# Attention put between the half steps of a triangular inverse, in one block with the delta rule

### What is the reference?

```python
def gated_delta_rule(q, k, v, g, beta, s0):          # chunks of DELTA_CHUNK tokens
    ...
    lower = jnp.where(strict, jnp.einsum('nbhid,nbhjd->nbhij', kb, kc) * decay, 0.0)
    tmat = lax.linalg.triangular_solve(lower + eye, jnp.broadcast_to(eye, lower.shape),
                                       left_side=True, lower=True, unit_diagonal=True)
    u = tmat @ (vc * bc[..., None])
    w = tmat @ (kb * jnp.exp(gcum)[..., None])
    ...
    S, o = lax.scan(step, s0.astype(jnp.float32), (qc, kc, u, w, qk, gcum))

def forgetting_attention(q, k_all, v_all, logf_all, past_len):
    ...
    s = jnp.einsum('bqhd,bkhd->bhqk', qi, k_all).astype(jnp.float32) * scale
    s = s + cqi[..., :, None] - ck[:, :, None, :]
    p = jax.nn.softmax(s, axis=-1)
    return jnp.einsum('bhqk,bkhd->bqhd', p.astype(v_all.dtype), v_all)

def trunk_layer(...):
    ...
    y_b = rmsnorm(o_d, p['norm_b_g'][l]) * jax.nn.silu(z_b...)
    mix = jnp.concatenate([y_a, y_b, y_c], axis=-1) @ p['w_out'][l]
    x = x + rmsnorm(mix, p['g_post_mix'][l])
    h = rmsnorm(x, p['g_pre_ffn'][l])
    f = (jax.nn.silu(h @ p['w_gate'][l]) * (h @ p['w_up'][l])) @ p['w_down'][l]
    x = x + rmsnorm(f, p['g_post_ffn'][l])
```

### What does the change do?

Delta rule and attention become one block, `mix_heads`. Pieces of attention are put by tables of step numbers (SCORES, TURNS, VALUES, FILLS) between the two half steps of the inverse on TensorE, and to match on ScalarE and VectorE. The inverse keeps two PSUM banks for the first product and one for the second; attention has two for the scores of one head at a time, one for the transposes, one for its output, one for the small products. Scores of two heads no longer run on two halves of the array at once, and there is one buffer of scored rows and one of turned ones. For units 1, 3 and 5 GpSimd makes the first level by two passes, in place of a copy on ScalarE and a predicated copy on VectorE. GpSimd weighs the sample's keys in four parts. All copies of turned scores go to ScalarE. Two biases are loaded at the start, the others as their buffer comes free. The weights' first four items are loaded behind the inverse. The norm of the delta output comes behind the recurrence. The matmuls that kept the clock before attention go.

```diff
+def mix_heads(nc, m):
...
+        inv = put("inv", of_blocks)
+        late = Place(nc, "dy", put.at, put.at + NMAT * HD * 4)
+        x = put("x", of_blocks)
...
+        inv_t = early("inv_t", of_blocks)
+        scored_rows = early("scored_rows", [P, SEQ])
+        pt = early("pt", [P, NC, P])
...
+        X_BANK, Z_BANK, TURN_BANK, SCORE_BANK, OUT_BANK, SIDE_BANK = 0, 2, 3, 4, 6, 7
+        GRAM_BANK = (0, 1, 2, 3, 6, 7)
+        out, bank = ps[:, OUT_BANK, 0:DW], ps[:, SIDE_BANK]
+        scores_out = ps[:, SCORE_BANK:SCORE_BANK + 2].rearrange("p b n -> p (b n)")
         half = lambda e: slice(e * HD, (e + 1) * HD)
...
+        SCORES = {5 * h - 2: h for h in range(1, H)}
+        EXPONENTS = {5 * h - 1: h for h in range(1, H)} | {0: 0}
+        TURNS = {5 * h + part: (h, part) for h in range(1, H) for part in range(2)} | {1: (0, 0), 2: (0, 1)}
+        VALUES = {5 * h + 2: h for h in range(1, H)} | {3: 0}
+        FILLS = {2: "q", 3: "v", 4: "ab", 5: "xs", 6: "dx", 9: "o", 15: "peak", 17: "top", 20: "den"}
...
+                for h in range(2):
                     load_bias(sp, m, h, m.bias[h], m.bias_in[h])
...
+                for h in range(2, H):
+                    sp.wait_ge(maxed, h - 1)
+                    load_bias(sp, m, h, m.bias[h], m.bias_in[h])
...
+                sp.wait_ge(maxed, H)
+                sp.wait_ge(pv_done, H)
+                sp.wait_ge(z_done, STEPS)
+                for n in range(PRELOADED):
+                    m.stream.load(sp, n)
+                sp.wait_ge(s_added, CHUNKS - 1)
+                for e in range(2):
+                    sp.dma_start(m.o_delta_p.rearrange("(i e) k v -> e k i v", e=2)[e], m.state[half(e)]).then_inc(stored, 16)
+                sp.wait_ge(stored, 16 * 5)
...
+                def first_terms(n):
+
+                    pool.wait_ge(lt_done, n + 1)
+                    pool.tensor_tensor(unit(inv_t, n), lt(n), table(MASKS).unsqueeze(1).broadcast_to([P, EACH, HD]),
+                                       ALU.mult).then_inc(first_added, 1)
+                    pool.wait_ge(first_added, n)
+                    pool.tensor_tensor(unit(inv_t, n), table(IDENT).unsqueeze(1).broadcast_to([P, EACH, HD]), unit(inv_t, n),
+                                       ALU.subtract).then_inc(first_added, 1)
+
+                first_terms(1)
+                mask_bias(0)
+                first_terms(3)
+                first_terms(5)
+                mask_bias(1)
...
+                for g in range(4):
+                    gather_keys(g)
...
+                pool.wait_ge(m.keys_in, 16 * NPAGE)
+                for part in range(4):
+                    weigh_keys(part)
...
+                def exponents(h):
+                    act.wait_ge(maxed, h + 1)
+                    act.activation(scored_rows[:], scored_rows[:], ACT.Exp, bias=neg_max[:, h:h + 1], scale=-1.0,
+                                   accum_out=total[:, h:h + 1]).then_inc(exp_done, 1)
+
+                def take_turned(h, part):
+                    act.wait_ge(turned, 2 * h + part + 1)
+                    if h >= 1:
+                        act.wait_ge(pv_done, h)
+                    act.copy(pt[:, 4 * part:4 * part + 4].rearrange("p b t -> p (b t)"), ps[:, TURN_BANK]).then_inc(pt_copied, 1)
...
                     act.wait_ge(x_done, k + 1)
-                    act.copy(columns(x, k % UNITS), ps[:, k % 4]).then_inc(x_copied, 1)
+                    act.copy(columns(x, k % UNITS), ps[:, X_BANK + k % 2]).then_inc(x_copied, 1)
+                    if k in TURNS:
+                        take_turned(*TURNS[k])
+                    if k in EXPONENTS:
+                        exponents(EXPONENTS[k])
+                    if FILLS.get(k) in ("q", "v", "ab", "xs", "o"):
+                        empty(FILLS[k])
...
+                act.wait_ge(o_copied, 2)
+                wait_emptied(act, "o")
+                act.activation(sq[:], y_delta, ACT.Square).then_inc(squared, 1)
+                root(act, small, eps_ready).then_inc(rooted, 1)
...
-                    dve.wait_ge(lt_done, n + 1)
-                    dve.wait_ge(started, n + 1)
-                    dve.copy_predicated(unit(inv_t, n), over(0), lt(n)).then_inc(masked, 1)
-                    dve.wait_ge(masked, n + 1)
+                    dve.tensor_tensor(lt(n), by_unit(GRAM_BANK[n]), lt(n), ALU.mult).then_inc(lt_done, 1)
+                    if n % 2 == 0:
+                        dve.wait_ge(lt_done, n + 1)
+                        dve.wait_ge(started, n // 2 + 1)
+                        dve.copy_predicated(unit(inv_t, n), over(0), lt(n)).then_inc(masked, 1)
+
+                def begin(n):
+
+                    if n % 2 == 0:
+                        dve.wait_ge(masked, n // 2 + 1)
+                    else:
+                        dve.wait_ge(first_added, n + 1)
                     dve.transpose(columns(inv, n), columns(inv_t, n)).then_inc(begun, 1)
...
                 def add_level(k):
...
                     dve.wait_ge(z_done, k + 1)
-                    dve.copy_predicated(unit(inv, k % UNITS), over(k // UNITS + 1), by_unit(4 + k % 4)).then_inc(t_added, 1)
+                    dve.copy_predicated(unit(inv, k % UNITS), over(k // UNITS + 1), by_unit(Z_BANK)).then_inc(t_added, 1)
 
...
+                def shift(h):
+
+                    dve.wait_ge(scores_done, h + 1)
+                    dve.wait_ge(bias_masked, h + 1)
+                    if h >= 1:
+                        dve.wait_ge(turned, 2 * h)
+                    dve.tensor_tensor_reduce(scored_rows[:], scores_out, m.bias[h][:], -SCALE, 3e38,
+                                             ALU.add, ALU.min, neg_max[:, h:h + 1]).then_inc(maxed, 1)
...
+                first_level(0)
+                begin(0)
+                first_level(1)
+                first_level(2)
+                begin(1)
+                begin(2)
+                shift(0)
+                first_level(3)
+                first_level(4)
+                begin(3)
+                begin(4)
+                first_level(5)
+                begin(5)
+                for k in range(1, STEPS + 1):
+                    add_level(k - 1)
+                    if k in SCORES:
+                        shift(SCORES[k])
+                    if k <= STEPS - UNITS:
+                        turn_level(k - 1)
+                    if FILLS.get(k) in ("dx", "peak", "top", "den"):
+                        empty(FILLS[k])
...
+                    if 11 <= k <= 14:
+                        sum_keys(k - 11)
...
+                dve.wait_ge(summed, 1)
+                step(dve.tensor_scalar(small[:, 0], ps[:, 6, 0:PAIRS * OWN], 1.0 / HD, RMS_EPS, ALU.mult, ALU.add))
+                dve.sem_inc(eps_ready, 1)
+                step(inverse_root(dve, step, small, rooted))
+                by_root = small[:, 1].rearrange("p (i t) -> p i t", i=PAIRS)
+                dve.scalar_tensor_tensor(out=y_delta, in0=y_delta, scalar=m.cols_b[:, NORM_B_G:NORM_B_G + 1], in1=by_root,
+                                         op0=ALU.mult, op1=ALU.mult).then_inc(normed, 1)
...
                     else:
                         pe.wait_ge(t_added, k - UNITS + 1)
-                    if k >= 4:
-                        pe.wait_ge(x_copied, k - 3)
+                    if k >= 2:
+                        pe.wait_ge(x_copied, k - 1)
                     for j in range(EACH):
                         for p in range(2):
-                            last = pe.matmul(ps[half(p), k % 4, j * HD:(j + 1) * HD], lt(n)[half(p), j], unit(inv, n)[half(p), j],
-                                             start=True, stop=True)
+                            last = pe.matmul(ps[half(p), X_BANK + k % 2, j * HD:(j + 1) * HD], lt(n)[half(p), j],
+                                             unit(inv, n)[half(p), j], start=True, stop=True)
                     last.then_inc(x_done, 1)
 
                 def t_times_x(k):
@@ -1424,15 +1744,109 @@
                     pe.wait_ge(x_copied, k + 1)
                     if k >= UNITS:
                         pe.wait_ge(t_turned, k - UNITS + 1)
-                    if k < 2:
-                        pe.wait_ge(lt_done, k + 5)
-                    if k >= 4:
-                        pe.wait_ge(t_added, k - 3)
+                    if k == 0:
+                        pe.wait_ge(lt_done, 3)
+                    else:
+                        pe.wait_ge(t_added, k)
                     for j in range(EACH):
                         for p in range(2):
-                            last = pe.matmul(ps[half(p), 4 + k % 4, j * HD:(j + 1) * HD], unit(inv_t, n)[half(p), j],
+                            last = pe.matmul(ps[half(p), Z_BANK, j * HD:(j + 1) * HD], unit(inv_t, n)[half(p), j],
                                              unit(x, n)[half(p), j], start=True, stop=True)
                     last.then_inc(z_done, 1)
+
+                def scores(h):
+
+                    if h >= 1:
+                        pe.wait_ge(maxed, h)
```

(129 more changed lines are left out.)

573 lines of the change are left out of this document (224 added, 349 removed).

### What did one profiled run look like?

How to read it: one execution, slowest core, us unless ns; L and a number is a source line. 1 busy time by engine, 2 the same in 40 slices (tenths; PEclk the granted TensorE clock), 3 DMA queues, 4 the chain that set the end, 5 groups by cost and what they waited for, 6 DMA issues and landing times. The chain is left out here.

```text
span 581.9 us, 13567 instructions; the slowest of 8 cores (574.7 to 581.9 us)
## 1 busy us (share of the span) xinstructions
PE 523.5 (90%) x5987; PEld 494.2 (85%) x5987; DVE 258.9 (44%) x548; ACT 168.2 (29%) x298; POOL 130.0 (22%) x111
## 2 busy tenths in 40 slices
PE   1999898799999799987999898779989999999993
PEld 1899597799998799886999887359987999999992
DVE  3864259545447760139777464263305310110114
ACT  4653443123314213673232243324012201000002
POOL 0360279211111382543121021650000000000000
PEclk9999996799999799958999999776569999999997
DMA  8681044111111524000333000950059999999300
GB/s 205 206 198 50 24 115 107 39 37 37 37 36 45 137 73 108 24 13 2 118 106 112 6 4 12 313 133 2 0 189 294 309 303 301 303 305 306 116 1 36
DMA packets 60274, 69.29 MB, mean 119 GB/s; under 512 B 6003, under 2 KB 52640, under 8 KB 60213
## 3 DMA queue, kind: packets, MB, share of 16 engines
q1 hardware_dynamic: 57611, 63.73, 36.8%
q0 software_dynamic: 2304, 4.22, 3.3%
q10 hardware_dynamic: 302, 0.49, 0.2%
HBM read 67.19 MB, written 1.31 MB: 118 GB/s over the span
## 5 line engine op out<-in xcount | busy, mean ns | idle before, releaser
L859 PE MATMUL pc_main<-h_hi,in_whi 128*128 128x342 f32 (+1 forms) x320 | 81.7, 329 | 11.2 <-POOL in_wlo L697 4.9
L859 PE MATMUL pc_main<-h_lo,in_whi 128*128 128x342 f32 (+1 forms) x320 | 79.8, 323 | 0.0
L859 PE MATMUL pc_main<-h_hi,in_wlo 128*128 128x342 f32 (+1 forms) x320 | 79.3, 321 | 0.0
L697 POOL TENSOR_TENSOR in_wlo<-in_raw,in_whi 128x1024 fp32r<-128x1024 f32 x21 | 54.6, 2605 | 107.9 <-ACT in_whi L872 107.8
L2069 PE MATMUL mf_ps<-mf_h,st_raw 128*128 128x129 f32 x672 | 76.7, 274 | 0.0
L2069 PEld LDWEIGHTS mf_ps<-mf_h,st_raw 128*128 128x128 f32 x672 | 75.8, 191 | 0.0
L859 PEld LDWEIGHTS pc_main<-h_hi,in_whi 128*128 128x128 f32 x320 | 60.5, 206 | 12.9 <-issue 6.8
L859 PEld LDWEIGHTS pc_main<-h_lo,in_whi 128*128 128x128 f32 x320 | 61.7, 207 | 0.2 <-issue 0.2
L859 PEld LDWEIGHTS pc_main<-h_hi,in_wlo 128*128 128x128 f32 x320 | 61.3, 206 | 0.0
L2057 PE MATMUL mf_ps<-mf_hid,st_raw 128*128 128x129 f32 x352 | 40.9, 275 | 0.0
L2057 PEld LDWEIGHTS mf_ps<-mf_hid,st_raw 128*128 128x128 f32 x352 | 40.1, 192 | 0.0
(11 more groups left out here) (410 smaller groups left out, 835.0 us busy)
## 6 DMA issues: line engine op xcount, KB each, us to landing
in_raw<-in_w_in SPq DMA_DIRECT2D x22, 512.0 KB, 4.4
st_raw<-in_w_gate SPq DMA_DIRECT2D x11, 1024.0 KB, 14.7
st_raw<-in_w_up SPq DMA_DIRECT2D x11, 1024.0 KB, 16.5
st_raw<-in_w_down SPq DMA_DIRECT2D x11, 1024.0 KB, 14.8
ld_x<-in_x_rows SPq DMA_DIRECT2D x8, 512.0 KB, 6.9
st_raw<-in_w_out SPq DMA_DIRECT2D x4, 1024.0 KB, 9.4
bias<-c_rows SPq DMA_DIRECT2D x6, 512.0 KB, 4.2
wv_raw<-in_w_in SPq DMA_DIRECT2D x8, 195.0 KB, 7.9
```

Of the source, the lines that this page charges most:

```text
L697: pool.tensor_tensor(ring.lo[s % ring.RAW][:], ring.raw[s % ring.RAW][:], ring.hi[s % ring.HIGH][:].bitcast(F32), ALU.subtract).then_inc(w ...
L859: last = pe.matmul(main[s % 2][:, g, 0:width], a[s % len(a)][:, k], c[:, k, cols], start=(k == 0 and n == 0), stop=(k == KD - 1 and n == 2))
```

### How fast was the old version?

| | |
|---|---|
| time, median of 3 runs | 588.71 us (587.76 to 589.09) |
| the profiled execution's own time | 583.67 us |
| its span on the slowest core (7) | 581.9 us; cores 574.7 to 581.9 |
| mean granted TensorE clock, core 7 | 0.914 |
| busy: TensorE matmul / VectorE / ScalarE / GpSimd | 523.5 / 258.9 / 168.2 / 130.0 us |
| inverse, TensorE matmuls | first at 263.8 us, last step's at 328.3 us |

### What happened to the run time?

Change in run time: +2.7%.

| | before | after |
|---|---|---|
| time, median | 588.9 us (587.76 to 591.49) | 606.92 us (603.47 to 622.34) |
| ratio to before | | 1.0271, 95% interval 1.0217 to 1.0325 |
| profiled span, by core | 574.7 to 581.9 us | 589.1 to 620.6 us |

What follows compares the result with a forecast made beforehand. The prediction took the inverse as bound by TensorE (28.11 of 28.50 us busy) and summed 588.7 - 63.4 + 37 + 8 + 10.5 = 580.8 us, taken as 580 us, range 570 to 590 us.

Steps and rivals of the forecast that it cites:

- the attention stage of 63.4 us: From the delta rule's last copy to the mix's first matmul; claimed to go away entirely, 63.4 us off the time.
- 37 us of TensorE work: Attention's matmuls moved between the inverse's half steps; about 34 us at full clock, unpaired scores, fewer clock-keeping matmuls: 37 us added.
- 8 us are lost to waits at its start and within it: In the inverse: VectorE and ScalarE delayed a step now and then, first updates held back at the start; 8 us for both.
- 10.5 us to the norm that now stands alone: Behind the last state: 7.0 us from root to POOL's product, some 3.5 us for square, sum and barrier.
- the two passes and the first reduction among the units: Start of the inverse: POOL's passes before every other unit and that reduction hold back first updates; part of 8 us.
- a delay "now and then": In the inverse, one bank for its product delays VectorE's reductions and ScalarE's exponents a step at times; part of 8 us.
- The rival named for the other side: In the inverse, one product bank and in-order queues stall TensorE 0.6 us in each of 30 steps; about 598 us; slower 0.15.

### Why was the prediction wrong?

The prediction was 580 us, 8 us faster, on this sum: the attention stage of 63.4 us goes, 37 us of TensorE work come into the inverse, 8 us are lost to waits at its start and within it, and 10.5 us to the norm that now stands alone. Measured were 606.9 us, 2.7% slower.

**What set the outcome: putting attention between the half steps lengthened the inverse from 64.6 to 123.1 us, by 58.5 us, for a stage of 58.8 us that it removed.** About 37.7 us of the growth are the work that was moved, and 20.8 us are lost time, which was forecast at 8. Nothing was gained there, and behind it 12.1 us of norm with its barrier, 3.8 us in the recurrence and 1.4 us ahead of the inverse came on top: -58.8 + 58.5 + 12.1 + 3.8 + 1.4 = +17.0 us.

- *TensorE's work was right.* 37 us were forecast at the upper clock; the pieces of attention take 37.7 us from start to start, the scores 1.91 us a head since two heads no longer run side by side.
- *The step that failed: 8 us for the start and for waits inside.* They cost 58.5 - 37.7 = 20.8 us. By estimate about 12 us of it are clock: TensorE ran at the lower of its two levels for 27.3 us of the inverse instead of 3.4, and half of the difference counts as lost. Up to 4.1 us are the start itself, where the second product comes 14.0 us after the first half step instead of 9.9; some of the moved work stands in it too, so these parts overlap. The rest is a step of the inverse of 2.01 us instead of 1.87 (4.2 us if all 30 steps were so) and short holes.
- *The largest single cause is GpSimd's part in the first level, the level that starts the inverse, and most of its price is the clock behind it.* GpSimd makes that level for every other unit by two passes. VectorE waited 5.0 us for the second passes, and its own predicated copy took 1.33 us beside GpSimd instead of 0.74. TensorE, with work for 7.88 of 13.70 us, then ran 17 us at clock 0.53 on core 0. With the first level of all units back on VectorE and ScalarE the inverse took 113.4 and 111.0 us in two trials instead of 123.1, and the stages up to the mix 169.1 and 166.2 us instead of 178.1. The span of the median core fell by some 8 us with it, from 598.0 to 599.4 us down to 589.5 to 591.9 us. With GpSimd's part and its waits left in, but six dummy matmuls in TensorE's idle time, the lower clock in the inverse went from 27.3 to 6.8 us and the inverse took 115.5 us: 7.6 us are the clock's. That kernel's whole time, 605.0 us once, was no better, as its slowest core kept 23.9 us at the lower clock.
- *The idle time was not carried on into the clock.* The prediction named both the two passes and the first reduction among the units, priced them at a part of 8 us, and gave no price to the clock behind them. The Trainium skill, in TensorE: Matmul & The Clock Gate (Part 1), says that the throttled state is the default and that activity releases it. The trace agrees that idle time went ahead of 0.53, and that with dummy matmuls in it the clock held at 1.00. It shows no such release for 17 us: the clock stayed at 0.53 while TensorE had a matmul in flight for 17.00 of 17.00 us, and here the measurement decides.
- *VectorE and GpSimd got in each other's way.* The copy of 1.33 us instead of 0.74 shows it. The Trainium skill, in SBUF — State Buffer (Who interferes with whom), says that a VectorE instruction with two inputs from SBUF and a GpSimd instruction that reads SBUF exclude each other for a whole instruction. The trace fits it in the main: GpSimd's pass ends at 267.85 us and the copy that was begun at 267.11 us ends 0.59 us later, and GpSimd's next pass, begun while the copy still ran, took 1.61 us where a later one took 1.26.
- *The single bank of the product carried the delay to TensorE.* The prediction had put a delay "now and then" for it into the same 8 us. Before the change the second product began ahead of VectorE's first update; now it waits until that update has emptied the bank, 2.82 us on core 0 and 1.6 to 3.1 us on the eight cores. With the first level back on VectorE and the same single bank the wait was 0.9 us at most, so the bank costs little once VectorE is not late. A kernel with more banks and GpSimd's part left in was not tried.
- *The norm was about right.* 10.5 us were forecast, 12.1 us measured, barrier included; without the norm the stretch is 4.1 us, so 8.0 us are its own. It was known and in the sum.
- *The recurrence was thought untouched and costs 3.8 us.* The first weights now stream into it at up to 430 GB/s, and TensorE shows holes in which it waits for nothing of the program. The prediction had no term for it. With the load moved behind the recurrence it took 32.8 us on the median core, as before. Moving it did not help in sum, since the store of the state then waited behind the weights (16.3 us to the mix instead of 12.1).
- *The stage removed was read too long.* 63.4 us is the attention of the slowest core; the median core had 58.8 us. That alone took 4.6 us off the forecast.
- *The rival named for the other side* was stalls at most steps through the single bank of the product, with the clock falling, and 598 us. Its 598 us lies nearer to the measured time, but by another way. The clock fell, but stalls at most steps did not occur: on core 0 TensorE waited 3.7 us in all for VectorE's updates, 2.8 of it at the start, and less than 1 us after it.

Even with the first level undone, the stages take 5 to 8 us more than before (166.2 and 169.1 against 161.4 us). The merge with its norm is then even (111.0 + 12.1 = 123.1 us or 113.4 + 12.1 = 125.5 us, against 64.6 + 58.8 = 123.4 us), and the rest is the recurrence and the start. Why some cores fall to the lower clock again 50 to 100 us into the merged stretch, and why the slowest core does so for longer, was not tried. On core 0 the fall, 70.7 us into it, comes behind short holes of TensorE beside the gathers of the sample's values and a wait of 1.34 us for VectorE; that these are its cause is not shown.

### What carries over to other kernels?

Moving a stage into another's gaps pays only if there are gaps: here the host stretch was full on TensorE (28.11 of 28.50 us), so the gain could only come from the clock and from latency, and it must be set against everything the removed stage was hiding. Price an idle stretch of TensorE at its length and at what the clock costs behind it (here 7.6 us of the inverse), and before taking work off a busy engine, check that it doesn't have to wait for the result at once: VectorE gave up a copy of 0.74 us per unit and waited 1.1 to 2.7 us for what replaced it. Read a stage's length on the median core as well as on the slowest.

### What did the runs show of the hardware that was not expected?

- After 13.7 us with TensorE busy for 7.88 us, the clock stayed at 0.53 for 17 us in which TensorE had a matmul in flight all the time (17.00 of 17.00 us); after 10.4 us with 8.84 us busy, or with dummy matmuls, the same 17 us ran at 1.00. Before the change 9.20 us with 5.25 us busy, nearly the same share as 7.88 of 13.70, were followed by 54.8 us at 0.99.
- Transfers of weights held up TensorE without any wait in the program: the recurrence took 36.5 us beside them and 32.8 us without. Around the gathers of a page, one half step of 32 matmuls came in three parts, core 0 after the change:

```profile
309.19 1.09 PE L1737 MATMUL dl_ps<-dl_inv,decay 64*64 64x64 f32 x24
309.95 1.01 POOL L197 DMA_INDIRECT s_keys<-in_cache_k,c_page_rows  x1 [0.30 <-issue]
310.62 0.39 PE L1737 MATMUL dl_ps<-dl_inv,decay 64*64 64x64 f32 x6 [0.34 <-issue]
...
311.35 0.28 PE L1737 MATMUL dl_ps<-dl_inv,decay 64*64 64x64 f32 x2 [0.34 <-issue]
```
